# Two mixture-of-experts stages: order of the weight loads, and one more place to load into

## The edit

The ready places of a mixture stage are listed in the order in which TensorE's program finishes with them, so that a load waits for nothing that comes later than the product that frees its place. `y_sb` becomes a sixteenth place: its first load waits for the router's product, the first point at which the scaled tokens are no longer read. The row of gains moves to the buffer of the packed tokens, and is spread in the last unit in place of unit 4. A shared block's memory is looked up when its product is written, not when it is planned. The number and the order of the slots, and all arithmetic, stay as they were.

```diff
-MOE_EXTRA = 9
+MOE_EXTRA = 10
...
-        self.extra = sb("more_slots", [P, MOE_EXTRA, SLOT])
-        w.extra([self.extra[:, j, :] for j in range(MOE_EXTRA)], 3 * (SHARED_BLOCKS + N_EXP + 1), self.begun())
+        self.extra = sb("more_slots", [P, MOE_EXTRA - 1, SLOT])
+        w.extra([self.extra[:, j, :] for j in range(MOE_EXTRA - 1)], 3 * (SHARED_BLOCKS + N_EXP + 1), self.begun())
+        w.load(RING + MOE_EXTRA - 1, k.y[:, :, :].rearrange("p c t -> p (c t)"), ("logits_T_product", self.n))
...
+        self.gain_row = self.hc[:, :, :].rearrange("p c s -> p (c s)")[:, 0:D]
...
         for p in range(self.UNITS):
-            self.expert_first.append(w.dram(w.to_use))
-            self.plan_unit(p)
-            if p == 0:
-                self.plan_shared(gate)
-            elif p < SHARED_BLOCKS:
-                self.plan_shared(w.take())
+            self.take_unit(p)
+            if p < SHARED_BLOCKS:
+                self.take_shared(gate if p == 0 else w.take())
+            if p in (0, 2):
+                self.shared_done(0, p // 2)
+            self.unit_done(p, 0)
+            self.unit_done(p, 1)
+            if p in (0, 2):
+                self.shared_done(1, p // 2)
+            elif p == 1:
+                self.shared_done(2, 0)
+            self.unit_done(p, 2)
+            if p == 2:
+                self.shared_done(2, 1)
         self.sync_at = w.to_load
...
-        for j, s in enumerate(slots):
-            w.done(s, (("packed_gate", n, p), ("packed_up", n, p), ("packed_down", n, p, 1))[j // x])
...
-        for s, name in zip(slots, ("shared_gate", "shared_up", "shared_down")):
-            w.done(s, (name, self.n, b))
+    def unit_done(self, p, m):
+        n, x = self.n, self.tiles(p)
+        for i, _ in self.expert_slots[p][m * x:(m + 1) * x]:
+            self.k.weights.done(i, (("packed_gate", n, p), ("packed_up", n, p), ("packed_down", n, p, 1))[m])
...
+    def shared_done(self, m, b):
+        self.k.weights.done(self.shared_slots[b][m], (("shared_gate", "shared_up", "shared_down")[m], self.n, b))
...
     def experts_pe(self, e):
...
-            if p == 4:
+            if p == self.UNITS - 1:
                 self.spread_pe(e, self.k.gain[:, self.i, 3, :])
             self.turn_pe(e, p)
...
     def experts_act(self, e):
...
-            if p == 4:
+            if p == self.UNITS - 1:
                 self.spread_act(e)
             self.turned_act(e, p)
```

More of the change, by code:

```diff
@@ L1328, in setup @@
         self.psilu, self.phid = sb("packed_silu", [P, FB]), sb("packed_hidden", [P, FB])
+        self.gain_row = self.hc[:, :, :].rearrange("p c s -> p (c s)")[:, 0:D]
         self.logits_T, self.row = self.phid[0:73, :], self.psilu[0:1, :]
         self.late, self.gates_T = self.psilu[:, 0:N_EXP], self.phid[0:N_EXP, :]
-        self.shared_slots, self.expert_slots, self.expert_first = [], [], []
+        self.shared_slots, self.expert_slots = [], []
         gate = w.take()
         for p in range(self.UNITS):
-            self.expert_first.append(w.dram(w.to_use))
-            self.plan_unit(p)
-            if p == 0:
-                self.plan_shared(gate)
-            elif p < SHARED_BLOCKS:
-                self.plan_shared(w.take())
+            self.take_unit(p)
[12 more added lines that the diff above has]
+                self.shared_done(2, 1)
@@ L1342, in setup, with take_unit @@
         self.sync_at = w.to_load
-    def plan_unit(self, p):
-        w, n, x = self.k.weights, self.n, self.tiles(p)
-        slots = [w.take() for _ in range(3 * x)]
+    def take_unit(self, p):
+        w = self.k.weights
+        slots = [w.take() for _ in range(3 * self.tiles(p))]
         self.expert_slots.append([(s, w.mem(s)) for s in slots])
-        for j, s in enumerate(slots):
-            w.done(s, (("packed_gate", n, p), ("packed_up", n, p), ("packed_down", n, p, 1))[j // x])
[L1351 to L1354, removed]
-        for s, name in zip(slots, ("shared_gate", "shared_up", "shared_down")):
-            w.done(s, (name, self.n, b))
+    def unit_done(self, p, m):
+        n, x = self.n, self.tiles(p)
+        for i, _ in self.expert_slots[p][m * x:(m + 1) * x]:
+            self.k.weights.done(i, (("packed_gate", n, p), ("packed_up", n, p), ("packed_down", n, p, 1))[m])
@@ L1358, in tiles, with take_shared @@
+    def take_shared(self, gate):
+        w = self.k.weights
+        self.shared_slots.append([gate, w.take(), w.take()])
+    def shared_done(self, m, b):
+        self.k.weights.done(self.shared_slots[b][m], (("shared_gate", "shared_up", "shared_down")[m], self.n, b))
     def tiles(self, p):
@@ L1499, in shared_gate_pe @@
         k, n = self.k, self.n
-        i, wt = self.shared_slots[b][0]
+        i = self.shared_slots[b][0]
+        wt = k.weights.mem(i)
         if fc == 0:
@@ L1511, in shared_up_pe @@
         k, n = self.k, self.n
-        i, wt = self.shared_slots[b][1]
+        i = self.shared_slots[b][1]
+        wt = k.weights.mem(i)
         ps = k.banks.take(e, (n, "shared_up", b), ("shared_hidden", n, b, 0))
@@ L1521, in shared_down_pe @@
         k, n = self.k, self.n
-        i, wd = self.shared_slots[b][2]
+        i = self.shared_slots[b][2]
+        wd = k.weights.mem(i)
         e.wait_ge(*k.weights.landed(i))
```

## The computation

```python
gl = (xt @ w_rg + b_rg).astype(jnp.float32)
g_sel = jnp.argmax(gl, axis=-1)
...
top_v, top_i = lax.top_k(el_sel, TOP_K)
gate = jax.nn.softmax(top_v, axis=-1) * p_sel[:, None]
...
def expert_block(args):
    xb, e = args
    hid = jax.nn.silu(xb @ w_gate[e]) * (xb @ w_up[e])
    return hid @ w_down[e]
...
ys = (jax.nn.silu(xt @ ws_gate) * (xt @ ws_up)) @ ws_down
y = y + jax.nn.sigmoid(xt @ w_sg) * ys
...
x = x + gt2 * rmsnorm_2(y, norm_w[i, 3])
```

## Where the time went without the edit

| what | value |
|---|---|
| time, median of 3 (lowest to highest) | 2774.86 us (2774.81 to 2780.56) |
| profiled execution: its own time, its span | 2774.35 us, 2772.6 us |
| busy: PE, PEld, DVE, ACT, POOL | 2399.7, 1782.8, 1140.6, 987.9, 83.1 us |
| weights and parameters read | 703.48 MB, 254 GB/s over the span |
| chain that ended last, by engine | PE 61%, DMA 27%, DVE 5%, ACT 4%, issue 2%, SPq 1% |
| of it, loads into `more_slots`, `weight_ring` | 17%, 9% |

### Its profile

One profiled execution on the slowest core, in us unless ns is written; L12 is line 12 of the kernel. 1 busy time (PEld: TensorE's weight loads), 2 busy tenths in 40 slices (PEclk: granted clock), 3 DMA queues, 4 the chain that ended last, 5 costly groups with the idle time before them and its releaser, 6 DMA issues.

```text
span 2772.6 us, 46199 instructions
## 1 busy us (share of the span) xinstructions
PE 2399.7 (87%) x19732; PEld 1782.8 (64%) x19732; DVE 1140.6 (41%) x1961; ACT 987.9 (36%) x1815; POOL 83.1 (3%) x100
## 2 busy tenths in 40 slices
PE   8999978999998999999899867777599988767786
PEld 6879756787887787778797433343298875333432
DVE  5547256655545753665565100111186441010111
ACT  5446144644445722464444111111165341111111
POOL 0000000000000011100010000000000200000000
PEclk9999899999999999999999988799899999988898
DMA  8435475653653412265357899999842068899997
GB/s 347 182 122 183 180 310 226 254 184 131 235 193 133 160 67 106 90 243 184 107 196 290 332 399 426 426 426 426 369 152 92 15 262 362 373 426 426 426 426 320
DMA packets 97275, 707.70 MB, mean 255 GB/s; under 512 B 10784, under 2 KB 10912, under 8 KB 11424
## 3 DMA queue, kind: packets, MB, share of 16 engines
q1 hardware_dynamic: 97056, 704.57, 63.5%
HBM read 703.48 MB, written 1.05 MB: 254 GB/s over the span
## 4 chain that ended last, share of the span: by engine, by line
PE 61%; DMA 27%; DVE 5%; ACT 4%; issue 2%; SPq 1%; POOL 0%; DVEq 0%; ACTq 0%
DMA more_slots<-weight_slots 17%; PE bank L852 12%; PE bank L854 12%; PE bank L853 12%; DMA weight_ring<-weight_slots 9%; PE bank L1715 6%; PE bank L2082 3%; SPq L442 1%; PE bank L2202 1%; PE bank L1527 1%; PE bank L1775 1%; PE bank L579 1%; PE bank L1108 1%; DVE x_sb L763 1%; PE bank L1125 1%
## 5 line engine op out<-in xcount | busy, mean ns | idle before, releaser
L1715 PE MATMUL bank<-more_slots,packed_h 128*32 128x256 f32 x2176 | 285.5, 485 | 119.9 <-DMA more_slots<-weight_slots 119.7
L1715 PE MATMUL bank<-weight_ring,packed_h 128*32 128x256 f32 x1920 | 293.7, 471 | 93.4 <-DMA weight_ring<-weight_slots 92.3
L1715 PEld LDWEIGHTS bank<-weight_ring,packed_h 128*32 128x32 f32 x1920 | 127.8, 134 | 214.7 <-DMA weight_ring<-weight_slots 126.6
L852 PE MATMUL bank<-source_hi_lo,weight_hi_lo 128*128 128x256 f32 x864 | 251.0, 291 | 13.2 <-DVE source_hi_lo L842 8.9
L1730 DVE TENSOR_TENSOR packed_hidden<-packed_silu,bank 128x256 f32<-128x256 f32 (+1 forms) x34 | 14.3, 421 | 602.6 <-ACT packed_silu L1723 602.6
L1715 PEld LDWEIGHTS bank<-more_slots,packed_h 128*32 128x32 f32 x2176 | 119.7, 138 | 218.8 <-DMA more_slots<-weight_slots 160.2
L852 PE MATMUL bank<-gate_up_hi_lo,x_hi_lo 128*128 128x512 f32 x640 | 253.6, 396 | 1.0 <-DVE gate_up_hi_lo L970 1.0
L854 PE MATMUL bank<-gate_up_hi_lo,x_hi_lo 128*128 128x512 f32 x640 | 249.6, 390 | 0.0
L853 PE MATMUL bank<-gate_up_hi_lo,x_hi_lo 128*128 128x512 f32 x640 | 249.4, 390 | 0.0
L853 PE MATMUL bank<-source_hi_lo,weight_hi_lo 128*128 128x256 f32 x864 | 245.8, 284 | 0.0
L854 PE MATMUL bank<-source_hi_lo,weight_hi_lo 128*128 128x256 f32 x864 | 245.6, 284 | 0.0
(11 more groups left out here) (612 smaller groups left out, 4431.7 us busy)
## 6 DMA issues: line engine op xcount, KB each, us to landing
weight_ring<-weight_slots SPq DMA_DIRECT2D x393, 1024.0 KB, 7.6
more_slots<-weight_slots SPq DMA_DIRECT2D x268, 1024.0 KB, 25.7
h_sb<-weight_slots SPq DMA_DIRECT2D x3, 1024.0 KB, 6.2
y_sb<-weight_slots SPq DMA_DIRECT2D x3, 1024.0 KB, 8.4
params_sb<-small_params SPq DMA_DIRECT2D x1, 2892.5 KB, 17.1
x_sb<-x_by_tokens SPq DMA_DIRECT2D x1, 1024.0 KB, 4.9
out_by_tokens<-x_sb SPq DMA_DIRECT2D x4, 256.0 KB, 2.4
params_sb<-small_params SPq DMA_DIRECT2D x1, 70.5 KB, 4.7
```

What stands on the lines that cost most here:

```text
L852: e.matmul(out, w[0], x[0], start=start, stop=False, skip_group_check=shared)
L1715: mm = e.matmul(ps[x * CAP:(x + 1) * CAP, m * FB:(m + 1) * FB], rows, wt[:, c * FB:(c + 1) * FB], start=c == 0, stop=c == C - 1)
```

## Measured

The kernel now needs 1.8% less time.

The changed kernel takes 2725.72 us (median; 2725.03 to 2727.28) against 2774.84 us of the kernel before: a ratio of 0.982 with a 95% interval of 0.9803 to 0.9837, 49.1 us less. The profiled execution took 2727.28 us, its span is 2725.5 us, 47.1 us less than before's.

What follows compares the result with a forecast made beforehand. The prediction took weight transfers at 426 GB/s to bound each mixture stage once under way. From 2774.9 us it took 46 us for both stages and added 4 us for the gain row: about 2733 us, 8 in 10 between 2724 and 2748.

Steps and rivals of the forecast that it cites:

- What bounds the stage: Mixture stages: transfers at 426 GB/s bound them from 1640 to 1900 us; only transfer time lost before saturation counts.
- The queue's waits for the shared expert's down and up products: First mixture stage: DMA queue waits, longest 21.7 and 23.6 us, leave transfers idle; the new order should remove this idle time.
- Two more loads early: Before unit 0's gate product: sixteenth place and shared gate's place let two loads out early, 4.9 of 6.7 us idle.
- The gaps: First stage at 1540, 1580 and 1590 us: idle transfers of 4.2, 5.7 and 8.1 us, all 18.0 us should go.
- The second stage was taken as equal to the first: Second mixture stage: runs the same program, so the same gain of about 23 us, 46 us for both.
- The gain row at the end: Last unit, between final up product and turn: 1.9 us of products unhidden; with ScalarE's copies 2 us a stage, 4 both.
- The way to a slower kernel: First units: idle time returns as waits elsewhere, only the 4 us at the ends remain, 2779 us; chance of slower 0.02.

## Afterwards

### Why the prediction was right, and which step of it missed

The main cause of the 49.1 us is the order of the list of weight loads, which took away the waits that left the transfers idle. With that order alone, and no sixteenth place (buffer of 1 MB) to load into, the kernel took 2731.68 us against 2776.60 us of the kernel before on the same chip, and the two mixture stages were 22.0 and 21.7 us shorter, of the 24.7 and 23.6 us that the whole change brings.

- **What bounds the stage: right.** The prediction held that a mixture stage ends with its last load, at some 426 GB/s, and that only transfer time lost ahead of saturation counts. In the kernel after, the loads run at 425 GB/s from 1640 to 1900 us as before, and the stages shortened by what the gaps at their start had cost.
- **The queue's waits for the shared expert's down and up products: right.** SyncE issues all loads in one order, and an unmet wait holds back ready loads. Before, its longest waits for these products in the first stage were 21.7 and 23.6 us, and the transfers ran out; in the new order they are 5.0 and 5.2 us, and from the first unit's gate product on the transfers never do. With a sixteenth place but the old order the stages were only 7.3 and 7.2 us shorter (2759.95 us), and the queue still stood still from 1586 to 1600 us, until the second shared down product.
- **Two more loads early, 4.9 us a stage: right in size.** The prediction let two loads more go out in the idle time at the stage's start. From 10 to 40 us after the start the rate rose from 302 to 372 GB/s, 2.1 MB or two loads. One, in the shared gate's place, comes with the order; the other, the sixteenth place, adds 2.8 and 1.9 us on top of the order, where a load takes 2.46 us.
- **The gaps, 18.0 us a stage: a little small.** They were read from the share of time in which the DMA engines were busy. The rates in the three stretches of 10 us that the sum was read from, at 1540, 1580 and 1590 us (214, 168 and 61 of 426 GB/s), say 5.0 + 6.1 + 8.6 = 19.6 us; with the 4.9 us this is 24.5 us, and the first stage gave 24.7. The second stage was taken as equal to the first; its own rows before the change, in the order stretch, length, busy times by engine, clock, DMA share, GB/s, were:

```profile
2300.00:2310.00 10.00, 10.00 (x40) 6.29 (x40) 0.83 (x3) 1.92 (x5) 0.00 (x0) 1.00 0.93 392
2310.00:2320.00 10.00, 9.97 (x69) 6.17 (x68) 1.93 (x3) 3.48 (x9) 0.00 (x0) 1.00 0.81 317
...
2340.00:2350.00 10.00, 10.00 (x67) 7.39 (x57) 1.58 (x5) 0.38 (x1) 0.00 (x0) 0.89 0.72 303
2350.00:2360.00 10.00, 9.48 (x53) 4.58 (x53) 3.21 (x5) 2.12 (x5) 0.00 (x0) 1.00 0.30 107
2360.00:2370.00 10.00, 4.88 (x15) 1.61 (x13) 0.00 (x0) 0.00 (x0) 0.00 (x0) 0.97 0.51 193
```

  By their rates 19.2 us are lost, 24.1 with the two loads; the stage gave 23.6.
- **The gain row at the end, 4 us for both stages: wrong.** The prediction said that in the last unit "nothing hides" the 1.9 us of products that spread this row, and put 2 us on each stage's end for them. Four down loads do hide them: they take 9.72 us from the last up load on, and TensorE, with its clock at full, needs 8.48 us to get to the down product, spread included. Without the spread there it arrives 1.8 us sooner, and the part of the product that needs the last load begins 9.72 us after the up load as before. The kernel with the spread moved back to unit 4 took 2729.32 us, ratio 0.9824 against 0.982, and its stages 506.80 and 500.51 us against 505.70 and 500.42.

So the 2733 us were 7 us above the measured 2725.72: 4 us of them the gain row, 2.3 us the gaps (48.3 us measured against 46), and the rest lies outside the two stages, where the traces scatter by more than that. The way to a slower kernel, that the idle time comes back as other waits, did not happen: TensorE frees places early enough with fifteen or sixteen of them.

What was not separated is the share of each of the moved entries of the list: that the shared gate's early place is worth one load is read off the sum (19.6 + 2.5 = 22.1 us against 22.0 measured in the first stage), not from a run of its own. With the order alone, 10 to 40 us after the stage's start, 0.6 MB more than before were moved in the first stage (323 against 302 GB/s) and 1.0 MB in the second (340 against 307), so one load fits the second stage better than the first.

### What to carry to other kernels

In a queue that issues in one order, list the loads by the time at which their places come free, not by the layout in memory: one entry with a late condition holds back all that are ready behind it. Lost transfer time is read more closely as missing bytes (rate against the full rate) than from the busy share, here 24.5 us against 23 where 24.7 were measured. It counts in the stretches ahead of saturation; in the saturated stretch itself this change moved nothing. Work moved into the last unit of a stage bound by transfers is free as long as it fits into the time of the last loads, so compare it with the span from the last wait but one to the last.

### What the runs showed of the hardware

The slack at the end of a stage depends on TensorE's granted clock, which differed between ends of stages that do the same work. In the last unit, TensorE waits for single loads and its mean granted clock is 0.71 in the stretches below; the up product that follows runs at either level. In the kernel with the gain row spread in unit 4, the stretches ahead of and during the last up product, first stage and then second stage:

```profile
1940.00:1953.60 13.60, 7.55 (x66) 3.07 (x66) 0.00 (x0) 0.00 (x0) 0.00 (x0) 0.71 1.01 424
1953.60:1960.00 6.40, 6.39 (x58) 2.85 (x58) 0.00 (x0) 0.00 (x0) 0.00 (x0) 0.55 1.01 426
2690.00:2701.40 11.40, 6.73 (x65) 2.87 (x66) 0.00 (x0) 0.00 (x0) 0.00 (x0) 0.71 1.01 422
2701.40:2705.00 3.60, 3.60 (x59) 1.97 (x59) 0.00 (x0) 0.00 (x0) 0.00 (x0) 1.00 1.02 432
```

The same product took 6.4 us at 0.55 (close to the lower level, 1.2 GHz) and 3.6 us at 1.00 (2.4 GHz). The end of a stage that falls at the lower level has 2.8 us less slack: in this kernel's first stage the down product began with no wait for a load even without the spread, 9.5 us after the up load. With the spread's 1.8 us it would begin 11.3 us after it, 1.6 us behind the 9.72 us of the last down load; that is an estimate, as no trace here has the spread behind an up product that ran wholly at the lower level. One comes near it. The kernel with the sixteenth place and the list in the old order spreads the row in the last unit too, and in its second stage the last up product, which began at 2739.51 us, took 5.14 us at a mean granted clock of 0.70:

```profile
2739.50:2744.60 5.10, 5.09 (x59) 2.41 (x59) 0.00 (x0) 0.00 (x0) 0.00 (x0) 0.70 0.97 408
...
2749.47 3.64 PE L1784 MATMUL bank<-more_slots,hidden_T 128*32 128x512 f32 x32 [0.57 <-issue]
```

Its down product began with no wait for a load, 9.96 us after the up load, and ended 13.60 us after it, against 13.34 us in the second stage of the changed kernel, where TensorE waited for the load: some 0.3 us of the spread were no longer hidden. So the spread was free in both stages of the changed kernel's trace, where the last up product ran at 1.00, but not at every clock.
